# A decoder layer of sparse attention mixers: the indexer in pairs of heads inside the first mixer's products, and the conditioning in blocks of columns

## Chip, cores and metric

One core of a Trainium2 chip runs the whole kernel. The metric is the device time in microseconds; the kernel before took 1008.26 us (median of three runs, 1006.06 to 1008.35). All data is float32.

## The reference, cut to what matters

The layer has 512 tokens of width 1024. What the change touches is the beginning: conditioning of the input by the vector c, one wide projection, and the scores of the indexer, which choose the keys of the first sparse attention.

```python
ada = (c @ w_ada[l] + b_ada[l])[:, None, :]
sh1, sc1, g1, sh2, sc2, g2 = jnp.split(ada, N_ADA, axis=-1)
h = x * (1.0 + sc1) + sh1
proj = h @ w_in[l]
q, k, v, qi, ki, wi, fl = jnp.split(proj, split_at, axis=-1)
...
# indexer: 8 heads of 64
rel = jax.nn.relu(jnp.einsum('bthd,bsd->bths', qib, ki))
score = jnp.einsum('bths,bth->bts', rel, wib) * (IDX_DIM ** -0.5)
score = jnp.where(key_pos[None, None, :] <= t[None, :, None], score, -jnp.inf)
_, sel = lax.top_k(score, k_top)          # k_top = 128
...
# four attention mixers, each gated, projected and summed
gate = jax.nn.sigmoid(h @ w_merge_gate[l, m])
term = gate * (o.reshape(B, S, MIX_WIDTH) @ w_branch[l, m])
```

After the mixers come an output projection, a layer norm, and a mixture of 16 experts; the change leaves them alone.

## The kernel before

Every engine has one instruction stream, ordered by hand and tied to the others by counting semaphores. A product `h @ w` is made in chunks of 128 output columns. A chunk of weights (512 KB, rows of 512 B) is loaded into one of four slots of `raw`; ScalarE rounds it into `whi` (`high`, L893); GpSimd writes the rest, `raw - whi`, into `wlo`, which shares its place with `raw` (`low`, L1489); h is held in the same way as `h_hi` and `h_lo`. TensorE then runs eight steps of k with three matmuls each (`split_product`, L577 to L579), 24 in all, into one of two banks `pj`, and ScalarE evicts it.

The start runs in stages. SP loads the first two conditioning components (8 MB, shift and scale) in eight pieces of 1 MB, the tokens between them, then three narrow slices of `w_in` into `w_x`, four query chunks of the indexer, two further conditioning rows, and the masks (L369 to L391). VectorE sums the conditioning rows weighted by c into `ada_sum`, shift first and then scale, sixteen operations of 1024 columns (L1077). TensorE turns the sums into columns (`columns`, L537, 16 matmuls) after seven of the eight transpositions of x (`turn_x`, L550). ScalarE makes the eight blocks of `h32` (L887), VectorE first their high parts (L1088) and then their low parts (L1091). TensorE makes the narrow product (keys of the indexer, head weights, forget gate; L566), then the four query chunks (L582 to L585), whose results ScalarE copies to `qiT` (L906) between further chunk splits. The forget gate needs an exponential and a logarithm on ScalarE (L901, L903).

Then comes the indexer, alone: 24 heads one by one (three query tiles of 256, 384 and 512 keys, eight heads each). TensorE multiplies (L597) into two alternating banks, ScalarE applies relu (L914) into two alternating buffers `logit`, VectorE adds with the head's weight (L1123, L1126).

Each of four mixers then has 16 chunks. Six of them (v, q, k) are a plain run of products, then eight gate chunks are laid by halves among the attention steps of eight pairs of heads (`scores`, `turn`, `values`), and two chunks hold the branch weights. Attention scores are made for two heads at once, on two halves of the rows, 256 keys at a time (L641). VectorE runs the top-k of one query tile (`topk`, sixteen rounds over 512 wide rows) at the start of each of the mixers one to three, and the fourth mixer uses all three. GpSimd adds the bias tables of the heads (`table`, L1512; in the fourth mixer L1519 and L1521) between its chunk splits, behind chunks 2, 3, 9 and 10. SP loads chunk j when the product of chunk j - 4 is done, with row loads and conditioning loads between (`turn_loads`).

## Time and profile before

| what | value |
|---|---|
| median of three runs | 1008.26 us |
| profiled execution | 1008.45 us, span 1006.6 us |
| TensorE matmul busy | 894.7 us, 89% of the span, 4015 records |
| VectorE busy | 562.0 us, 56% |
| ScalarE busy | 436.3 us, 43% |
| GpSimd busy | 325.1 us, 32% |
| mean granted TensorE clock | 0.938 of full |
| moved by DMA | 221.40 MB, mean 220 GB/s |
| chain that ended last | TensorE 67%, issue 10%, GpSimd 8%, VectorE 7%, DMA 3%, ScalarE 3% |

The chain follows what ended last back from the last instruction, step by step. A row of an engine's order of time merges neighbours of one kind, and in brackets says how long the engine was idle before and what released it.

### The profile page before, as it was taken

To read this page: it belongs to the slowest core of one execution; us is meant where nothing else is said; L and a number is where in the kernel's file an instruction comes from. 1 tells how busy PE (TensorE), PEld (TensorE's weight loads), DVE (VectorE), ACT (ScalarE), POOL (GpSimd) and SP (SyncE) were. 2 spreads that over 40 slices of the span, in tenths; PEclk is the share of its full clock that TensorE was granted. 3 is DMA by queue.
4 is the path that set the end of the run, shared out by engine and by line. 5 is a ranking of instruction groups with operands and counts; after the bars stand their busy time and mean duration, and the time that the engine had idled before them with its cause. 6 is when DMAs were issued, how large, how long until landed. Compare 5 with 4: busy or idle time off the path is not lost.

```text
span 1006.6 us, 11651 instructions
## 1 busy us (share of the span) xinstructions
PE 894.7 (89%) x4015; PEld 649.5 (65%) x4015; DVE 562.0 (56%) x951; ACT 436.3 (43%) x718; POOL 325.1 (32%) x192
## 2 busy tenths in 40 slices
PE   1798999999999999999999996189999999999950
PEld 0574777787778877787776554166676676677620
DVE  4735854558454954412443456646766766666527
ACT  0324344543545254624452111456666666756411
POOL 0241435476446736484545012510000000000066
PEclk9786899999999999999999997589999999999985
DMA  8940246435552656434645716659999999999352
GB/s 349 290 127 22 72 150 232 154 104 165 179 198 83 177 162 218 130 112 151 210 139 199 258 78 216 244 207 327 384 383 385 383 378 387 388 371 375 118 184 108
DMA packets 131880, 221.40 MB, mean 220 GB/s; under 512 B 8608, under 2 KB 70388, under 8 KB 131592
## 3 DMA queue, kind: packets, MB, share of 16 engines
q1 hardware_dynamic: 124792, 195.83, 56.4%
q10 hardware_dynamic: 4752, 16.78, 4.2%
q0 software_dynamic: 2304, 8.39, 2.3%
q8 instruction: 18, 0.29, 0.1%
q14 instruction: 14, 0.11, 0.0%
HBM read 206.01 MB, written 23.15 MB: 228 GB/s over the span
## 4 chain that ended last, share of the span: by engine, by line
PE 67%; issue 10%; POOL 8%; DVE 7%; DMA 3%; ACT 3%; SPq 0%; POOLq 0%; DVEq 0%; ACTq 0%
PE bank L843 11%; PE bank L577 7%; PE bank L579 6%; PE bank L578 6%; PE bank L815 6%; PE bank L817 6%; PE bank L816 6%; PE bank L719 6%; PE bank L597 2%; POOL arena L1512 2%; DMA arena<-in_w_ada 2%; POOL wlo L1489 2%; PE bank L664 2%; PE bank L805 2%; POOL arena L1521 1%
## 5 line engine op out<-in xcount | busy, mean ns | idle before, releaser
L1489 POOL TENSOR_TENSOR wlo<-arena,whi 128x1024 fp32r<-128x1024 f32 x68 | 163.6, 2410 | 268.0 <-ACT whi L893 268.0
L577 PE MATMUL bank<-h_hi,whi 128*128 128x512 f32 x480 | 193.5, 403 | 5.2 <-DVE h_lo L1091 2.1
L579 PE MATMUL bank<-h_hi,wlo 128*128 128x512 f32 x480 | 188.8, 393 | 0.0
L578 PE MATMUL bank<-h_lo,whi 128*128 128x512 f32 x480 | 188.7, 393 | 0.0
L843 PE MATMUL bank<-arena,bc 128*128 128x512 f32 x256 | 114.3, 600 | 0.8 <-DVE bc L1401 0.8
L577 PEld LDWEIGHTS bank<-h_hi,whi 128*128 128x128 f32 x480 | 91.4, 190 | 27.5 <-issue 5.8
L1577 POOL DMA_INDIRECT arena<-y_slots,slot_i x8 | 7.6, 956 | 304.3 <-DMA y_slots<-soft 302.4
L579 PEld LDWEIGHTS bank<-h_hi,wlo 128*128 128x128 f32 x480 | 91.2, 190 | 19.7
L578 PEld LDWEIGHTS bank<-h_lo,whi 128*128 128x128 f32 x480 | 91.5, 191 | 17.7
L817 PE MATMUL bank<-w_lo,hs_hi 128*128 128x512 f32 x256 | 101.2, 395 | 0.0
L1174 DVE CUSTOM_DVE_ANT_0 soft<-bank,arena 128x128 f32<-128x128 f32 (+3 forms) x64 | 28.7, 486 | 121.8 <-issue 121.7
L987 ACT ACTIVATE w_hi_u<-arena 128x1024 fp32r<-128x1024 f32 x64 | 62.5, 1048 | 71.3 <-PE bank L817 64.4
L843 PEld LDWEIGHTS bank<-arena,bc 128*128 128x128 f32 x256 | 48.0, 192 | 55.8 <-issue 54.7
L1387 DVE TENSOR_TENSOR w_lo<-arena,w_hi_u 128x1024 fp32r<-128x1024 f32 x64 | 76.9, 1244 | 10.0 <-ACT w_hi_u L987 10.0
L942 ACT ACTIVATE soft<-soft,npeak 128x128 f32<-128x128 f32 (+3 forms) x64 | 35.5, 556 | 98.2 <-DVE npeak L1177 98.1
L1387 DVE TENSOR_TENSOR w_lo<-arena,w_hi_g 128x1024 fp32r<-128x1024 f32 x64 | 75.0, 1215 | 1.2 <-ACT w_hi_g L987 1.2
L893 ACT ACTIVATE whi<-arena 128x1024 fp32r<-128x1024 f32 x68 | 70.9, 1050 | 0.0
L929 ACT ACTIVATE bc<-bank 128x512 f32<-128x512 f32 x32 | 18.7, 597 | 116.0 <-PE bank L579 116.0
L987 ACT ACTIVATE w_hi_g<-arena 128x1024 fp32r<-128x1024 f32 x64 | 62.2, 1042 | 9.2 <-DVE most_i L1349 9.2
L1392 DVE TENSOR_TENSOR hs_lo<-bc,hs_hi 128x1024 fp32r<-128x1024 f32 x16 | 19.8, 1239 | 76.1 <-ACT hs_hi L997 76.1
L815 PE MATMUL bank<-w_hi_g,hs_hi 128*128 128x512 f32 x128 | 52.9, 413 | 6.6 <-DVE hs_lo L1392 5.6
L719 PE MATMUL bank<-arena,mixedT 128*128 128x512 f32 x128 | 56.5, 594 | 2.2 <-issue 2.2
(187 smaller groups left out, 1497.0 us busy)
## 6 DMA issues: line engine op xcount, KB each, us to landing
arena<-in_w_exp_gate SPq DMA_DIRECT2D x16, 2048.0 KB, 10.7
arena<-in_w_exp_up SPq DMA_DIRECT2D x16, 2048.0 KB, 10.3
arena<-in_w_exp_down SPq DMA_DIRECT2D x16, 2048.0 KB, 10.2
arena<-in_w_ada SPq DMA_DIRECT2D x32, 512.0 KB, 4.8
arena<-in_w_merge_gate SPq DMA_DIRECT2D x32, 512.0 KB, 3.8
arena<-in_w_in SPq DMA_DIRECT2D x28, 512.0 KB, 4.0
arena<-row_bias SPq DMA_DIRECT2D x16, 640.0 KB, 5.3
arena<-in_w_ada SPq DMA_DIRECT2D x8, 1024.0 KB, 12.3
```

The source lines that it names most:

```text
L577: pe.matmul(ps[:], whi[:, slot, k, :], h_hi[:, k, :], start=(k == 0), stop=False)
L578: pe.matmul(ps[:], whi[:, slot, k, :], h_lo[:, k, :], start=False, stop=False)
L579: mm = pe.matmul(ps[:], wlo[:, slot, k, :], h_hi[:, k, :], start=False, stop=(k == KC - 1))
L719: mm = pe.matmul(ps[:], mixedT[:, k, t * P:t * P + P], w_o[:, half, k, :], start=(k == 0), stop=(k == KC - 1))
L815: pe.matmul(ps[:], hs_hi[slot][:, k, :], w_hi[:, u, cut], start=(k == 0), stop=False)
L816: pe.matmul(ps[:], hs_lo[slot][:, k, :], w_hi[:, u, cut], start=False, stop=False)
L817: mm = pe.matmul(ps[:], hs_hi[slot][:, k, :], w_lo[slot][:, 4 * which + u, cut], start=False, stop=(k == KC - 1))
L843: mm = pe.matmul(banks[6 + half][:], sel_hidT[:, f, :], w_ed[slot][:, f, 512 * half:512 * half + 512], start=(f == 0), stop=(f == FC - 1))
L893: act.activation(whi[:, j % RING], raw[:, j % RING], ACT.Copy).then_inc(hi_r, 1)
L987: act.activation((w_hi_g, w_hi_u)[which][:, u, :], src[:, 2 * u:2 * u + 2, :].rearrange("p k n -> p (k n)"), ACT.Copy).then_inc(w_hi_r, 1)
L1387: dve.tensor_tensor(w_lo[slot][:, 4 * which + u, :], src[:, 2 * u:2 * u + 2, :].rearrange("p k n -> p (k n)"), (w_hi_g, w_hi_u)[which][:, ...
L1489: pool.tensor_tensor(wlo[:, slot], raw[:, slot], whi[:, slot].bitcast(F32), ALU.subtract).then_inc(lo_r, 1)
```

## The change

The conditioning is made in three blocks of columns instead of two components: columns 0 to 511, 512 to 767 and 768 to 1023 of shift and scale together. Blocks 0, 1, 2 are loaded in eight pieces each (512 KB with rows of 2 KB, then 256 KB with rows of 1 KB), summed (eight operations each, 1024 or 512 wide), turned to columns and applied separately. The products that need h at once, the narrow one and the four query chunks, are accumulated block by block: the query chunks get buffers of their own for both parts (`qi_hi`, `qi_lo`) and four banks of their own, so all four stay open. The masks are loaded after the query chunks. For the last two blocks ScalarE makes the high parts of h.

The indexer takes two heads at a time, in the form of the attention scores. Its twelve pairs are placed inside the six plain products of the first mixer, one in the middle and one at the end of each; ScalarE evicts two heads in one operation from the double bank `sc_both`. The first mixer is therefore written out ahead of the loop on TensorE and ScalarE, and VectorE's mixers are all written out. Top-k moves from mixers one to three to mixers two to four, with each tile's own width (512, 384, 256), and the fourth mixer's first two bias tables stand behind chunk 5.

```diff
-XT_BANKS = [0, 1, 2, 4, 5, 6, 7, 1]
+XT_BANKS = [1, 2, 6, 7, 1, 2, 1, 2]
+BLOCKS = ((0, 4), (4, 6), (6, 8))
...
-        ada1_w = part(0, 64).rearrange("p (m k n) -> p m k n", m=2, k=KC)
+        ada1_w = [part(at, 2 * kb).rearrange("p (k m n) -> p k m n", k=KC, m=2)
+                  for at, kb in ((0, 16), (16, 8), (32, 8))]
...
                  nc.alloc_sbuf_tensor_at("hs_lo1", [P, KC, P], F32R, offset=bc_at)]
+        qi_hi = [nc.alloc_sbuf_tensor_at(f"qi_hi{i}", [P, KC, P], F32R,
+                                         offset=mask_at + 4096 * i if i < 3 else arena_at + 52 * 1024) for i in range(CH0)]
+        qi_lo = [nc.alloc_sbuf_tensor_at(f"qi_lo{i}", [P, KC, P], F32R, offset=bc_at + 4096 * i) for i in range(CH0)]
...
+        sc_both = ctx.enter_context(nc.psum_tensor("sc_both", [P, 2, 512], F32))
+        banks += [sc_both[:, 0], sc_both[:, 1]]
...
+            def ada1_load(b, i):
+                first, stop = BLOCKS[b]
+                for m in range(2):
+                    src = w_ada[:, 2 * i:2 * i + 2, m * D + P * first:m * D + P * stop]
+                    sp.dma_start(ada1_w[b][:, 2 * i:2 * i + 2, m], src).then_inc(ada1_in[b][i], 16)
+
+            for i in range(KC // 2):
+                ada1_load(0, i)
             sp.dma_start(tokens[:], x_dram).then_inc(x_in, 16)
...
+            for i in range(CH0):
+                sp.wait_ge(ada1_s, i + 1)
                 raw_load(i, w_in[:, :, OFF_QI + P * i:OFF_QI + P * i + P])
...
+            for b in (1, 2):
+                for i in range(KC // 2):
+                    ada1_load(b, i)
+            sp.dma_start(rows_dram[0:2], a["alibi"][1:3]).then_inc(rows_out, 16)
+            sp.dma_start(rows_dram[3], a["alibi"][0]).then_inc(rows_out, 16)
+            for j in range(RING):
+                sp.wait_ge(lo_r, j + 1)
+                chunk_load(j, 1)
+            sp.wait_ge(ada1_s, 2 * KC)
             ada_load(2, 0)
             ada_load(2, 1)
...
-            sp.dma_start(rows_dram[0:2], a["alibi"][1:3]).then_inc(rows_out, 16)
-            sp.dma_start(rows_dram[3], a["alibi"][0]).then_inc(rows_out, 16)
+            sp.wait_ge(ada1_s, 3 * KC)
+            sp.wait_ge(rows_out, 32)
+            row_load(0, 0)
+            row_load(0, 1)
             sp.wait_ge(pj_free[0], 1)
...
             for i in range(ST):
                 sp.dma_start(rows_dram[2, :, OFF[i]:OFF[i + 1]], fgs[:, 2, 0:P * i + P]).then_inc(forget_out, 16)
-
-            for j in range(RING):
-                sp.wait_ge(pj_full, 3 + j)
-                chunk_load(j, 1)
+            sp.wait_ge(qi_full, CH0)
+            sp.dma_start(mask_t[:], a["masks"].rearrange("m p n -> p m n")).then_inc(masks_in, 16)
...
+                    if j == (5 if step else 7):
                         sp.wait_ge(bias_r, 4 * n + 1)
                         row_load(n, 2)
-                    if j == 6:
+                    if j == (6 if step else 8):
                         sp.wait_ge(bias_r, 4 * n + 2)
...
+                    pe.wait_ge(h_ready, k - 3 if k < 6 else k - 1)
                 for t in range(ST):
...
+            def ada1_columns(b):
+
+                first, stop = BLOCKS[b]
...
+                mm.then_inc(ada1_c, 1)
...
+            def x_product(b):
+
+                for k in range(*BLOCKS[b]):
+                    pe.wait_ge(h_ready, k + 1)
+                    mm = pe.matmul(pj[0][0:ROWS_X, :], w_x[:, k, :], h32[:, k, :], start=(k == 0), stop=(k == KC - 1))
+                return mm
...
+            def qi_product(i, b):
+
+                pe.wait_ge(lo_r, i + 1)
+                for k in range(*BLOCKS[b]):
+                    pe.wait_ge(h_lo_r, k + 1)
+                    ps = banks[4 + i]
+                    pe.matmul(ps[:], qi_hi[i][:, k, :], h_hi[:, k, :], start=(k == 0), stop=False)
+                    pe.matmul(ps[:], qi_hi[i][:, k, :], h_lo[:, k, :], start=False, stop=False)
+                    mm = pe.matmul(ps[:], qi_lo[i][:, k, :], h_hi[:, k, :], start=False, stop=(k == KC - 1))
+                return mm
+
...
-                mm = pe.matmul(pj[0][0:ROWS_X, :], w_x[:, k, :], h32[:, k, :], start=(k == 0), stop=(k == KC - 1))
-            mm.then_inc(pj_full, 1)
+            x_product(0)
+            for i in range(CH0):
+                if i == CH0 - 1:
+                    ada1_columns(1)
+                qi_product(i, 0)
+            x_product(1)
+            turn_x(6)
+            turn_x(7)
+            for i in range(CH0):
+                if i == CH0 - 1:
+                    ada1_columns(2)
+                qi_product(i, 1)
+            x_product(2).then_inc(pj_full, 1)
+            qi_product(0, 2).then_inc(qi_full, 1)
+            qi_product(1, 2).then_inc(qi_full, 1)
             pe.wait_ge(pj_free[0], 1)
             for t in range(ST):
                 mm = pe.transpose(pj[1][:, t * NX:t * NX + NX], soft[ROW_F:ROWS_X, 5, t * P:t * P + P],
                                   eye[ROW_F:ROWS_X, ROW_F:ROWS_X])
             mm.then_inc(pj_full, 1)
+            qi_product(2, 2).then_inc(qi_full, 1)
+            qi_product(3, 2).then_inc(qi_full, 1)
 
...
+            def index_pair(m):
+
+                i, pair = m // (IH // 2) + 1, m % (IH // 2)
+                if m == 0:
+                    pe.wait_ge(qi_out, CH0)
+                    pe.wait_ge(ki_in, 32)
+                    pe.wait_ge(ada1_r, len(BLOCKS))
+                else:
+                    pe.wait_ge(ix_relu, m)
+                w = P * i + P
+                for at in range(0, w, 256):
+                    end = min(at + 256, w)
+                    for b in range(2):
+                        lo = DH * b
+                        mm = pe.matmul(sc_ps[b][:, at:end], qiT[lo:lo + DH, pair, i * P:i * P + P],
+                                       kiT[lo:lo + DH, at:end], start=True, stop=True)
+                mm.then_inc(ix_full, 1)
+
...
                     pe.wait_ge(lo_r, CHN * n + CH0 + j + 1)
-                    split_product(ps, j % RING).then_inc(pj_full, 1)
+                    if indexer:
+                        split_product(ps, j % RING, range(KC // 2))
+                        index_pair(2 * j)
+                        split_product(ps, j % RING, range(KC // 2, KC)).then_inc(pj_full, 1)
+                        index_pair(2 * j + 1)
+                    else:
...
+            def h_block(b):
+                act.wait_ge(ada1_r, b + 1)
+                for k in range(*BLOCKS[b]):
+                    act.wait_ge(xt_full, k + 1)
+                    act.activation(h32[:, k, :], banks[XT_BANKS[k]][:], ACT.Identity, bias=ada_c[:, 0, k:k + 1],
+                                   scale=ada_c[:, 1, k:k + 1]).then_inc(h_ready, 1)
+                    if b:
+                        act.wait_ge(h_ready, k + 1)
+                        act.activation(h_hi[:, k, :], h32[:, k, :], ACT.Copy).then_inc(h_hi_late, 1)
 
...
-            high(0, 1)
+            h_block(0)
+            for i in range(CH0):
+                act.wait_ge(raw_in[i], 16)
+                act.activation(qi_hi[i][:], raw[:, i], ACT.Copy).then_inc(hi_r, 1)
+            h_block(1)
+            h_block(2)
+            high(CH0, 0)
...
+            def index_relu(m):
+                w = P * (m // (IH // 2) + 1) + P
+                act.wait_ge(ix_full, m + 1)
+                if m >= 2:
+                    act.wait_ge(ix_acc, 2 * m - 2)
+                act.activation((logit, prob)[m % 2][:, :, 0:w], sc_both[:, :, 0:w], ACT.Relu).then_inc(ix_relu, 1)
...
+            def ada1_of(b):
+                first, stop = BLOCKS[b]
+                dve.wait_ge(ada1_c, b + 1)
+                dve.tensor_tensor(ada_c[:, 0, first:stop], sc_ps[1][:, first:stop], cols[:, 8 + first:8 + stop], ALU.add)
+                dve.scalar_tensor_tensor(out=ada_c[:, 1, first:stop], in0=sc_ps[1][:, 8 + first:8 + stop], scalar=1.0,
+                                         in1=cols[:, 16 + first:16 + stop], op0=ALU.add, op1=ALU.add).then_inc(ada1_r, 1)
+
...
+            ada1_part(1, range(KC))
+            ada1_part(2, range(KC // 2))
+            ada1_of(1)
+            h_lower(4)
+            h_lower(5)
+            ada1_part(2, range(KC // 2, KC))
+            ada1_of(2)
+            h_lower(6)
+            h_lower(7)
...
-                        dve.scalar_tensor_tensor(out=score[:, i - 1, 0:w], in0=logit[:, n % 2, 0:w], scalar=wi,
+                        dve.scalar_tensor_tensor(out=score[:, i - 1, 0:w], in0=part_of, scalar=wi,
                                                  in1=score[:, i - 1, 0:w], op0=ALU.mult, op1=ALU.add).then_inc(ix_acc, 1)
                     n += 1
                 dve.wait_ge(ix_acc, n)
...
+                w = P * i + P
+                dve.wait_ge(ix_mask, i)
+                dve.tensor_copy(work[:, 0:w], score[:, i - 1, 0:w]).then_inc(topk_step, 1)
+                for s in range(TOPK // 8):
...
 
-            with dve.Fori(0, 3) as n:
-                topk(n)
+            mixer(0)
+            for n in range(1, MIXERS):
+                topk(ST - n)
                 mixer(n)
-            mixer(3)
 
...
+            for i in range(CH0):
+                pool.wait_ge(hi_r, i + 1)
+                pool.tensor_tensor(qi_lo[i][:], raw[:, i], qi_hi[i][:].bitcast(F32), ALU.subtract).then_inc(lo_r, 1)
+            low(CH0, 0)
+            low(CH0 + 1, 1)
+            pool.wait_ge(pj_full, 1)
+            pool.wait_ge(h_lo_r, KC)
+            pool.memset(mixedT[:], 0.0).then_inc(mixed_zero, 1)
...
+                    if j == 0:
+                        pool.wait_ge(masks_in, 16)
+                        pool.wait_ge(forget_out, 16 * ST)
...
+                behind = (5, 5, 9, 10) if indexer else (2, 3, 9, 10)
                 for j in range(2, CHN if indexer else CHN + 1):
                     low(CHN * n + CH0 + j, j)
-                    if j in (2, 3, 9, 10):
-                        table((2, 3, 9, 10).index(j))
+                    for head in range(HPM):
+                        if behind[head] == j:
+                            table(head)
```

## Rows read from the trace of the kernel before

**Rows 1.** Chain of waits, first 300 us: start us, us, what.
```profile
5.58 19.76 DMA arena<-in_w_ada
...
33.64 3.59 PE bank L537 x16
37.53 5.46 ACT mixedT L887 x8
...
43.45 9.12 DVE h_lo L1091 x8
...
82.09 23.23 PE bank L597 x40
105.33 0.72 PE bank L577
...
140.02 0.24 PE bank L579
```

**Rows 2.** Stretches of 5 us: busy by engine, granted clock, DMA share, GB/s.
```profile
60.00:65.00 5.00, 5.00 (x23) 4.13 (x22) 0.00 (x0) 1.66 (x2) 2.10 (x1) 1.00 0.41 111
...
85.00:90.00 5.00, 5.00 (x11) 2.31 (x10) 2.63 (x6) 2.06 (x6) 0.00 (x0) 0.50 0.00 0
```

**Rows 3.** SP's queue in order of time: start us, us, issues.
```profile
14.11 16.19 SPq L378 DMA_DIRECT2D soft<-in_w_in  x3
...
31.16 3.95 SPq L341 DMA_DIRECT2D arena<-in_w_in  x4
```

**Rows 4.** Transfers: 14 to 26 us; fortieths of 30 to 38 us; issues until 110 us.
```profile
DMA packets 1263, 4.92 MB, mean 410 GB/s; under 512 B 62, under 2 KB 62, under 8 KB 1263
...
GB/s 287 247 185 113 30 39 39 44 25 25 8 74 95 87 169 264 302 351 346 340 346 346 341 335 292 294 292 289 294 292 287 289 292 289 292 289 287 289 287 292
...
kiT<-soft SPq DMA_DIRECT2D x2, 128.0 KB, 2.3
```

**Rows 5.** Order of time of the first 110 us: start us, us, engine, line.
```profile
22.92 2.79 PE L550 MATMUL bank<-eye,tokens 128*128 128x128 f32 x12 [19.11 <-DMA tokens<-in_x]
...
39.94 9.46 PE L566 MATMUL bank<-mixedT,soft 128*104 128x512 f32 x16
...
44.01 5.59 POOL L1489 TENSOR_TENSOR wlo<-arena,whi 128x1024 fp32r<-128x1024 f32 x2 [42.31 <-ACT whi L893]
...
54.80 1.28 ACT L903 ACT_TABLE_LOAD   x1
...
97.72 0.75 DVE L1126 SCALAR_TENSOR_TENSOR arena<-soft,wi_t,arena 128x512 f32<-128x512 f32 x1 [0.35 <-ACT soft L914]
...
109.33 0.69 DVE L1140 MAX8 best<-arena 128x8 f32<-128x512 f32 x1
```

**Rows 6.** Line of the low parts of h: ns min/median/max, first and last start.
```profile
L1091 DVE TENSOR_TENSOR h_lo<-mixedT,h_hi x8: 677/681/2835, 43.4 to 51.9; 128x512 fp32r<-128x512 f32 x8
```

**Rows 7.** Order of time of ScalarE within the first mixer's products.
```profile
118.53 0.60 ACT L929 ACTIVATE bc<-bank 128x512 f32<-128x512 f32 x1 [3.89 <-PE bank L579]
119.02 1.05 ACT L893 ACTIVATE whi<-arena 128x1024 fp32r<-128x1024 f32 x1
123.97 0.60 ACT L929 ACTIVATE bc<-bank 128x512 f32<-128x512 f32 x1 [3.89 <-PE bank L579]
```

**Rows 8.** Chain of waits, 205 to 560 us: attention scores, 128, 384 and 512 keys.
```profile
250.78 0.45 PE bank L641 x4
...
292.09 0.85 PE bank L641 x8
...
299.37 1.06 PE bank L641 x8
```

**Rows 9.** Order of time in the fourth mixer: GpSimd 420 to 560 us, VectorE's first logits.
```profile
445.06 2.97 POOL L1521 TENSOR_TENSOR arena<-arena 128x256 f32<-128x256 f32 x3
...
458.62 2.39 POOL L1489 TENSOR_TENSOR wlo<-arena,whi 128x1024 fp32r<-128x1024 f32 x1 [2.54 <-ACT whi L893]
...
469.66 0.28 DVE L1174 CUSTOM_DVE_ANT_0 soft<-bank,arena 128x128 f32<-128x128 f32 x1 [33.73 <-issue]
```

177 lines of the change are left out of this document (67 added, 110 removed).

## The prediction

> **What bounds the kernel now.** I read first the page's slices, then the chain of waits of the first 300 us, then the stretches of 5 us, then each engine's own order of time, and last the transfers. The chain of the start [rows 1] is a line of stages that hardly overlap: the 8 MB of conditioning weights arrive and are summed on VectorE until 33.6; TensorE turns the sums into columns; ScalarE makes eight blocks of h; VectorE makes their low parts (9.12 us); from 52.6 TensorE runs the four indexer query chunks, until 77.3; and from 78 to 105.3 come the 24 indexer heads, 23.23 us of them in one unbroken piece of the chain. The first mixer's own products start only at 105.3 and end at 140.26. The stretches show what TensorE was doing meanwhile: during the indexer heads it ran at a granted clock of 0.50, the lower of its two levels, 1.2 GHz, with about eleven matmuls in 5 us, while from 60 to 65 it held 1.00 (2.4 GHz) and ran 23 [rows 2]. So the first 105 us are latency, and from the first mixer on TensorE is the bound: a chunk product comes every 5.44 us, as ScalarE's evictions show (118.53, then 123.97) [rows 7]. The change touches the first 140 us, and a little of the fourth mixer. All that lies between and behind has the same instructions.
>
> **Start-up: when can the first mixer begin?** I rebuild the clock of the start from durations above, and call the start of the first mixer's products T0 (105.3 before).
> Transfers. In a backlog of 4 KB rows the engines moved 410 GB/s; of 512 B rows (the query chunks) 290, with up to 346 at their start [rows 4]. Block 0 is now 4.2 MB and the tokens 2.1 MB. With the stream running from about 4.6 us they are in at about 4.6 + 6.3/0.41 = 20, against 10.5 MB and some 29 us before; the first transposes, which waited for the tokens until 22.92 [rows 5], move to about 20.5. The narrow loads behind them (ki, gate and head weights) blocked the queue for 16.19 us, because it was full, and the query chunks were issued from 31.16 [rows 3]. Full by the same amount, it frees about 10 us earlier (4.2 MB less ahead), so the query chunks are issued from 21 and flow from 23 to 30 (2.1 MB at 300 GB/s). Blocks 1 and 2 follow, 4.2 MB in rows of 1 KB. No row of this kind stands in the trace; the bounds are 290 (12 + 2.5 us) and 410 GB/s (10.2 us), and I take 350, between the two nearest, so 12 us: block 1 is in at about 36, half of block 2 at 39, all of it at 42, plus some 2 us until the engine sees it (a 128 KB transfer took 2.3 us in all [rows 4]).
> Engines. Block 0's eight sums keep up with their arrival and end near 17, its columns near 18.5, h of the first four blocks near 24.3 (0.68 us each, from 5.46/8 [rows 1]). The narrow product takes four steps of 0.43 to 0.86 us (before: sixteen records, 9.46 us, waits in it [rows 5]). The query chunk is split by ScalarE (1.05 us [rows 7]) and GpSimd (2.8 us beside VectorE [rows 5], 2.39 alone [rows 9]); GpSimd paces this part: low parts at about 30, 32, 35 and 37. Twelve matmuls take 2.7 us at the higher clock and 5.1 at the lower, so TensorE ends the four partial products of block 0 at 42 to 44.
> Block 1 is the knot. VectorE's order puts half of block 2's sums before it reads block 1's columns: 39 + 2 + two sums of 0.75 us (a 512-wide multiply-add [rows 5]) gives 42.3. ScalarE then makes h and its high part for two blocks (4 x 0.65, to 44.9), VectorE the low parts (0.68 us each when GpSimd is quiet [rows 6], to 45.6) and then the last four sums (to 48.7). TensorE has in this time the narrow product, two turns of x and three partial products (to 50.8), then the columns of block 2. That gives conditioning at 51.7, h of the last two blocks at 52.4 and 53.7, the last low part at 55.0. Then follow twenty-four matmuls of block 2 at 0.227 us (5.4 us), delayed by the narrow product's eviction, which stands behind two chunk splits on ScalarE (2 x 1.05 us [rows 7]): its transposes come at 57.2, and the last two query chunks end at 60.5. **T0 = 60.5**, 44.8 us earlier. Bounds: 55 if the 1 KB rows run at 410 and nothing queues; 71 if TensorE stays at its lower clock for the last 48 query matmuls (0.2 us each).
>
> **Indexer inside the products.** Removed: the serial 28 us from 77.3 to 105.3. Added to TensorE: twelve pairs. The attention scores have the same form, two heads on two halves of the rows, 256 keys at a time: four records 0.45 us (128 keys), eight records 0.85 us (384) and 1.06 us (512) [rows 8]. For 256 keys I take half of 1.06. Sum: 4 x (0.53 + 0.85 + 1.06) = 9.8 us. The products themselves: 6 x 5.44 = 32.7 us. Before they took 35.0, since the first ten ran at the lower clock after the slow indexer (105.33 takes 0.72 [rows 1]); that comes back. Is a pair covered? After a product ScalarE evicts (0.60), splits the next chunk (1.05 [rows 7]) and evicts the pair (1.05 at most): 2.7 us, against one pair and half a product on TensorE, 3.2 to 3.8 us. VectorE adds two heads at 0.5 to 0.75 us a pair, 1.5 us at most in slots of 3.3 us or more. So it is covered with half a microsecond to spare. The first pair is not: ScalarE reaches the query evictions only after the forget gate's exponential, a table load of 1.28 us [rows 5] and the logarithm, so the first pair can go at about 64, 0.8 us late. Phase: 32.7 + 9.8 + 0.8 = 43.3 us against 35.0. Here the trace shows a lock: low parts of h took 0.68 us in the middle, but 2.84 us where GpSimd was subtracting, 2.8 us long [rows 5, 6]. VectorE's head sums read two tiles, so each may be held by one GpSimd operation of 2.4 us. This costs nothing in my sum, as a delay of 2.4 + 1.5 us still ends before the buffer is wanted two pairs later.
> The Trainium skill (SBUF — State Buffer, "Who interferes with whom") says that a VectorE operation with two SBUF inputs and a GpSimd operation that reads SBUF exclude each other for a whole instruction. By it GpSimd's splits would be held too, and a chain of held operations could reach TensorE; that is the second rival. The trace agrees as far as the 2.84 us go.
>
> **Top-k moved.** It was hidden under the products of mixers 1 to 3; now it lies under those of mixers 2 to 4, narrower each time. VectorE was idle for 33.73 us there in the fourth [rows 9]. A top-k is sixteen rounds of a maximum (0.69 us at 512 wide [rows 5]) and a replacement of about the same length, with issue some 24 us; half as wide, 16 to 24 us. Cost 0. If the cover were gone it would be those 16 to 24 us.
> **Tables of the fourth mixer.** Both first tables stand behind the sixth chunk's split instead of the third's and fourth's. That split ended at 461.0 and a table takes 3.4 us (a narrow part, estimated at 0.4, and 2.97 [rows 9]): ready at 467.9, wanted at 469.7. The next split then ends near 470.3, where TensorE wants it at 469.6. I take 0.7 us; bounds 0 and 3. The row loads on the SP queue move behind chunks 7 and 8, and what queues there (chunk 8) is wanted 12 us later: 0.
> **Masks, alibi rows, one memset, order on SP and GpSimd.** The masks (2 MB) are loaded when the query chunks are done, at 60.5, in by 68, while GpSimd wants them after the third split, at 69, and VectorE much later. Cost 0 to 1.5, I take 0. If late, the low parts queued behind that table on GpSimd would hold TensorE by as much. Unrolled loops: 0, bounds -1 to +2.
>
> **Sum.** -44.8 (start) + 8.3 (43.3 - 35.0) + 0.7 = -35.8 us. The profiled execution took 1008.45 us, its span being 1006.6; the median of the three runs is 1008.26, 0.2 below it. 1008.45 - 35.8 = 972.65, against the median 972.5. I forecast **972.5 us**.
>
> **Rivals.**
> 1. *The start is late by transfers* (chance 0.18). Against the change speaks that pieces of 256 KB with rows of 1 KB replace pieces of 1 MB with rows of 4 KB; the 290 GB/s of 512 B rows speak for some of it, the still full queue against more. With 200 GB/s in blocks 1 and 2 (+9 us) and 290 in block 0 (+4): T0 = 73.5, and 985.5 us.
> The Trainium skill (DMA: Bandwidth & Descriptors, "Measured (HBM→SBUF, 128 partitions, SWDGE, issued from GpSimd)") advises transfers of 1 MiB and more for three quarters of the peak and lists 138 GB/s at 64 KB. An estimate by it for 256 KB would lie well under 341 GB/s, and so on this rival's side; the trace's 512 KB pieces at 290 to 346 GB/s agree in direction, one transfer behind the other.
> 2. *Pairs pace TensorE* (0.08). The chain matmul, eviction, two sums, each held by GpSimd, ends last in every pair. The most it can be is that the indexer costs what it did, 28 us instead of 10.6: +17, 990 us. For it: the lock. Against it: two buffers and a whole half product between pairs.
> 3. *The start is better* (0.08): T0 = 55 or below by the lower bound of the transfers, no late first pair: 966 us.
> 4. *Slower than before* (0.03). One mechanism: the gaps around partial products and pairs leave TensorE at 1.2 GHz from the query chunks to the end of the first mixer's products, as it was from 85 to 90 [rows 2]. Then 96 query and 144 product matmuls cost 0.2 us more each (48 us) and the pairs twice (9.8): 1030 us. It decides from 36 us, about 180 matmuls at the lower level. Against it: between 60 and 65 the products held 1.00 with the same gaps at evictions.
> 5. *The change does not do what it says* (0.01): the first mixer waits for the same last input, 1008 us.
>
> **From cases to numbers.** The forecast has 0.62, with its own range 966 to 979 (T0 55.5 to 66, tables 0 to 1.5). With rivals 1 and 3 partly taken in, 0.8 or more lies between 964 and 987. About 0.3% (3 us) is what a measurement of this kernel can tell from no change. Faster by more than that: 0.96; within: 0.01; slower: 0.03.
>
> **What would show it.** The first matmul of the mixer's first product near 60 (right: start-up); the six products ending near 104, with granted clock 1.00 and no piece of TensorE idle over 0.5 us but before the first pair (right: pairs covered); idle of TensorE ended by ScalarE's pair evictions (rival 2); the last conditioning sum waiting for its transfer past 47 (rival 1); attention stages still 65.6 us; the first logits of the fourth mixer delayed by under 1 us. I am wrong if the products' phase exceeds 48 us or T0 is beyond 71.

## The result, and the profile after

| | before | after |
|---|---|---|
| median of four runs | 1007.16 us | 989.38 us (987.79 to 990.37) |
| profiled execution, span | 1008.45, 1006.6 us | 989.75, 987.7 us |
| mean granted TensorE clock | 0.938 | 0.952 |

The ratio is 0.9822, with an interval of 0.9807 to 0.9837. The change is faster by 17.8 us, half of the 35.8 us forecast, and 989.38 lies 2.4 us above the range. The page of the changed kernel begins:

```profile
span 987.7 us, 11562 instructions
...
PEclk9999999999999999999999996599999999999975
```

Each digit is the granted clock of a fortieth of the span (24.7 us), and 9 stands for 0.9 or more. It now stays there until the router; in the page of before the second to fifth were 7, 8, 6 and 8. Two shorter dips hide in these slices, as the stretches of 5 us below show. The chain of waits of the first 130 us (start us, us, what), to be held against [rows 1]:

```profile
33.20 2.70 DVE soft L1144
35.99 2.70 DVE soft L1144
38.79 0.76 DVE soft L1144
...
62.86 2.77 DVE arena L1184
...
69.51 1.28 ACT L968
...
71.45 2.07 ACT bc L971 x4
73.57 1.22 PE sc_both L645 x4
...
117.28 0.47 issue
117.75 1.05 ACT whi L952
118.80 0.92 ACT soft L977
119.75 2.05 DVE arena L1213
```

Seven sums of block 1 are one shape (L1144), and two of them take 2.70 us, the others 0.76. Then comes the forget gate (L1184 to L968, with an operation of 3.20 us at L1186 between them), then the query copies (L971), and the first pair (L645) at 73.57. The long bar of the indexer, 23.23 us in [rows 1], is gone; what is new is a queue of small things. VectorE's and GpSimd's own orders of time show what the long operations shared their time with:

```profile
32.39 0.70 DVE L1147 TENSOR_SCALAR soft<-arena,cols 128x512 f32<-128x512 f32 x1 [1.85 <-DMA arena<-in_w_ada]
33.20 9.76 DVE L1144 SCALAR_TENSOR_TENSOR soft<-arena,cols,soft 128x512 f32<-128x512 f32 x7
...
61.52 1.30 DVE L1182 TENSOR_SCALAR arena<-soft,b_f 4x512 f32<-4x512 f32 x1 [1.69 <-ACT soft L963]
62.86 2.77 DVE L1184 SCALAR_TENSOR_TENSOR arena<-arena 4x512 f32<-4x512 f32 x1
65.56 3.27 DVE L1186 TENSOR_SCALAR arena<-arena 4x512 f32<-4x512 f32 x1
```

```profile
27.57 10.57 POOL L1582 TENSOR_TENSOR qi_lo<-arena,qi_hi 128x1024 fp32r<-128x1024 f32 x4 [25.86 <-ACT qi_hi L957]
60.13 4.95 POOL L1578 TENSOR_TENSOR wlo<-arena,whi 128x1024 fp32r<-128x1024 f32 x2 [22.00 <-ACT whi L952]
65.03 3.51 POOL L1587 MEMSET mixedT<- 128x4096 f32 x1
```

The operation at 62.86 ends (65.63) just after GpSimd's second subtraction (65.08), and the one at 65.56 (68.83) just after its memset (68.54), though both cover only four rows of 512 elements. TensorE's order of time and the stretches of 5 us (busy by engine, granted clock, DMA share, GB/s) show what that costs:

```profile
43.01 1.33 PE L574 MATMUL sc_both<-ones,soft 128*128 128x1 f32 x8 [4.30 <-DVE soft L1144]
...
73.57 1.22 PE L645 MATMUL sc_both<-kiT,bc 64*128 64x256 f32 x4 [5.16 <-ACT bc L971]
79.07 0.70 PE L645 MATMUL sc_both<-kiT,bc 64*128 64x256 f32 x4
82.66 0.70 PE L645 MATMUL sc_both<-kiT,bc 64*128 64x256 f32 x4
86.26 0.70 PE L645 MATMUL sc_both<-kiT,bc 64*128 64x256 f32 x4
...
93.67 0.92 PE L645 MATMUL sc_both<-kiT,bc 64*128 64x256 f32 x8
97.49 0.92 PE L645 MATMUL sc_both<-kiT,bc 64*128 64x256 f32 x8
...
109.14 1.14 PE L645 MATMUL sc_both<-kiT,bc 64*128 64x256 f32 x8
113.14 1.13 PE L645 MATMUL sc_both<-kiT,bc 64*128 64x256 f32 x8
```

```profile
30.00:35.00 5.00, 5.00 (x23) 4.02 (x22) 3.04 (x3) 1.21 (x2) 5.00 (x2) 1.00 1.10 345
...
45.00:50.00 5.00, 5.00 (x15) 3.25 (x15) 2.75 (x7) 2.71 (x4) 0.00 (x0) 0.80 1.18 312
...
70.00:75.00 5.00, 1.43 (x5) 0.79 (x6) 2.80 (x4) 3.64 (x7) 0.00 (x0) 0.59 0.00 0
75.00:80.00 5.00, 5.00 (x17) 3.55 (x18) 0.84 (x2) 1.23 (x3) 0.00 (x0) 0.72 0.64 190
```

TensorE idles twice. It waits 4.30 us for VectorE's last sum of block 1, and the mean granted clock from 45 to 50 is 0.80. It waits 5.16 us for the query copies before the first pair; the clock sinks to a mean of 0.59 from 70 to 75, and the first pair takes 1.22 us where later ones of its width take 0.70.

### The profile page after: what moved, and what is told of

It is laid out like the page before. It is cut to its first block, busy times and chain, and to the rows that moved or that the text cites. A ratio compares the mean times of both kernels' runs of the same rounds, so it can differ in the third digit from the quotient of the medians.

```text
span 987.7 us, 11562 instructions
## 1 busy us (share of the span) xinstructions
PE 879.8 (89%) x4047; PEld 643.1 (65%) x4047; DVE 568.0 (58%) x958; ACT 436.7 (44%) x710; POOL 325.9 (33%) x191
## 4 chain that ended last, share of the span: by engine, by line
PE 61%; DVE 12%; issue 10%; POOL 8%; ACT 4%; SPq 3%; DMA 2%; POOLq 0%; DVEq 0%; ACTq 0%
PE bank L898 11%; PE bank L774 6%; PE sc_both L870 6%; PE sc_both L872 6%; PE sc_both L871 6%; PE bank L626 4%; PE bank L628 4%; PE bank L627 4%; DVE arena L1231 2%; POOL arena L1605 2%; DVE best L1229 2%; POOL wlo L1578 2%; PE bank L718 2%; PE bank L860 2%; PE bank L747 1%
## 5 line engine op out<-in xcount | busy, mean ns | idle before, releaser
L1578 POOL TENSOR_TENSOR wlo<-arena,whi 128x1024 fp32r<-128x1024 f32 x64 | 153.4, 2400 | 221.0 <-ACT whi L952 221.0
L626 PE MATMUL bank<-h_hi,whi 128*128 128x512 f32 x448 | 180.8, 403 | 3.1 <-POOL wlo L1578 2.1
L628 PE MATMUL bank<-h_hi,wlo 128*128 128x512 f32 x448 | 175.4, 391 | 0.0
L627 PE MATMUL bank<-h_lo,whi 128*128 128x512 f32 x448 | 175.2, 391 | 0.0
L872 PE MATMUL sc_both<-w_lo,hs_hi 128*128 128x512 f32 x256 | 101.1, 395 | 0.0
L626 PEld LDWEIGHTS bank<-h_hi,whi 128*128 128x128 f32 x448 | 84.5, 189 | 25.0 <-issue 6.9
L628 PEld LDWEIGHTS bank<-h_hi,wlo 128*128 128x128 f32 x448 | 84.4, 188 | 18.2
L627 PEld LDWEIGHTS bank<-h_lo,whi 128*128 128x128 f32 x448 | 84.7, 189 | 16.0
L1263 DVE CUSTOM_DVE_ANT_0 soft<-sc_both,arena 128x128 f32<-128x128 f32 (+3 forms) x64 | 28.7, 487 | 90.5 <-issue 90.4
L870 PE MATMUL sc_both<-w_hi_g,hs_hi 128*128 128x512 f32 x128 | 52.7, 412 | 6.5 <-DVE hs_lo L1481 5.5
```

The lines of the kernel that those rows point to most:

```text
L626: pe.matmul(ps[:], whi[:, slot, k, :], h_hi[:, k, :], start=(k == 0), stop=False)
L627: pe.matmul(ps[:], whi[:, slot, k, :], h_lo[:, k, :], start=False, stop=False)
L628: mm = pe.matmul(ps[:], wlo[:, slot, k, :], h_hi[:, k, :], start=False, stop=(k == KC - 1))
L870: pe.matmul(ps[:], hs_hi[slot][:, k, :], w_hi[:, u, cut], start=(k == 0), stop=False)
L872: mm = pe.matmul(ps[:], hs_hi[slot][:, k, :], w_lo[slot][:, 4 * which + u, cut], start=False, stop=(k == KC - 1))
L1578: pool.tensor_tensor(wlo[:, slot], raw[:, slot], whi[:, slot].bitcast(F32), ALU.subtract).then_inc(lo_r, 1)
```

## The experiments

All ratios are against the kernel before on the same chip. Versions a to d, f to i and k to n ran on three chips, where the kernel before took 1006.55, 1007.28 and 1006.88 us; between these groups, and against the changed kernel (0.9822), ratios are compared. Small letters name the versions; f is built on a and b, g on f, h and i on g, k and l on i, m on l; the others on the changed kernel.

**Which wait holds the first pair?** My theory was what I call the lock: a VectorE operation that meets one of GpSimd stands still until that ends. The rival was the order of ScalarE alone, which copies the query chunks only behind the forget gate. Version a copies the four query chunks ahead of the gate's exponential and logarithm:

```diff
+            for i in range(CH0):
+                act.wait_ge(qi_full, i + 1)
+                act.activation(qiT[:, i, :], banks[4 + i][:], ACT.Copy).then_inc(qi_out, 1)
             act.wait_ge(fg_step, 3)
             act.activation(fgs[:, 1, :], fgs[:, 1, :], ACT.Exp, scale=-1.0).then_inc(fg_ln, 1)
...
-            for i in range(CH0):
-                act.wait_ge(qi_full, i + 1)
-                act.activation(qiT[:, i, :], banks[4 + i][:], ACT.Copy).then_inc(qi_out, 1)
```

> The changed kernel, with ScalarE copying the four query chunks before the forget gate's exponential and logarithm. Order theory: the first pair came 5.2 us late only because the query copies stood behind the forget gate, which VectorE finished at 68.9 in place of about 63. Then TensorE's idle time before the first pair (5.2 us) falls under 1 us, the granted clock stays 1.00 (worth some 2.4 us more), the fourth product step is not interrupted, and the time falls by 5 to 8 us, to 981 to 985. Transfer theory (the indexer keys or chunks land late and would hold the pair anyway): idle stays over 3 us and the time within 2 us of 989.4. The start of the first product stays at 65.5 in both.

Measured 986.92 us (984.33 to 988.96), 0.9809 [0.9793, 0.9826]. By the ratios that is 1.3 us under the changed kernel, inside the two intervals, and not the 5 to 8 us expected; what the edit did is read from the trace. The first pair came at 68.28, 5.3 us sooner, without a stall. But the masks stand on SP's queue behind the forget gate's rows, which are no earlier, and the chain of this version now runs through them:

```profile
77.82 7.37 DMA mask_t<-in_masks
...
88.63 2.66 POOL wlo L1578
```

GpSimd waited for the masks with a weight split queued behind; the end of the phase, the step of the chain ahead of its last chunk split, came only 1.6 us sooner (115.71 against 117.28). So the order was one cause of the late first pair, and most of what it gave was taken by the next wait.

Version b has GpSimd's memset wait until the gate's three first operations are done:

```diff
+            pool.wait_ge(fg_step, 3)
             pool.memset(mixedT[:], 0.0).then_inc(mixed_zero, 1)
```

> The changed kernel, with GpSimd's 3.5 us clearing of mixedT held back until VectorE has done its three short forget-gate operations. Lock theory: these took 7.3 us (61.5 to 68.9) in place of 1.5 because three GpSimd operations held them; with the clearing out of the way the third takes under 0.6 us, the exponential starts near 65.9 in place of 68.9, the first pair comes about 3 us earlier, and the time is 986 to 987. If the slow operations have another cause (narrow tiles of four partitions, operand waits), the third still takes 3 us and nothing changes.

Measured 987.08 us (985.75 to 987.41), 0.98 [0.9783, 0.9816]. VectorE's order of time:

```profile
65.59 0.41 DVE L1186 TENSOR_SCALAR arena<-arena 4x512 f32<-4x512 f32 x1
```

The same operation at the same time takes 0.41 us instead of 3.27, and the first pair moves from 73.57 to 70.75. Nothing else of that operation was changed, so the lock is shown for a memset too. Version c takes GpSimd's long work out of block 1's sums: the low parts of the query weights are left out of the query products, and one element stands for each.

```diff
-                pool.tensor_tensor(qi_lo[i][:], raw[:, i], qi_hi[i][:].bitcast(F32), ALU.subtract).then_inc(lo_r, 1)
+                pool.tensor_tensor(qi_lo[i][:, 0, 0:1], raw[:, i, 0, 0:1], qi_hi[i][:, 0, 0:1].bitcast(F32), ALU.subtract).then_inc(lo_r, 1)
```

> The changed kernel, where GpSimd makes only one element of each query chunk's low part, and TensorE's third matmul of each step reads the high part again: the low parts of the query weights are left out, all else is as it was. Lock theory: two of block 1's sums on VectorE were held 2.7 us each by these subtractions and one low part of h too; without them block 1's eight sums take 6.5 us from 32.4 on, end at 39 in place of 42.9, and the first product begins about 4 us earlier (61.5), the time is 984 to 987. Transfer theory: the sums would have waited for their rows anyway; they then end at 41 or later, with idle time ended by transfers, and less than 2 us is won.

Measured 984.76 us (984.2 to 985.27), 0.9783 [0.9766, 0.9799].

```profile
32.75 5.93 DVE L1144 SCALAR_TENSOR_TENSOR soft<-arena,cols,soft 128x512 f32<-128x512 f32 x7
```

Seven sums take 5.93 us and not 9.76, TensorE waits 0.21 us for the last of them where it waited 4.30, the granted clock from 40 to 50 is 1.00, and the mixer's first product begins at 61.21 instead of 65.53. The first pair still waits 5.16 us and also comes 4.3 us sooner. So the lock at block 1's sums costs the start 4.3 us.

**Where does the gain come from?** Version d makes all twelve pairs in a row ahead of the first mixer, on TensorE and ScalarE, and leaves the blocks as they are:

```diff
-            mixer(0, indexer=True)
+            for m in range(IPAIRS):
+                index_pair(m)
+            mixer(0)
...
```

> One part undone: all twelve pairs run one after the other between the query chunks and the first mixer's products, none inside them. Each pair then shows its chain of matmul, eviction and two sums. Embedding theory: the pairs cost their chain, about 1.6 to 2.7 us each at the lower clock level, 22 to 28 us in all, where inside the products they cost 12 to 13; the time is 998 to 1004, so most of the gain from the indexer comes from the place, not from the pairing. Pairing theory: two heads at a time suffice, the serial pairs take 14 to 16 us and the time is within 4 us of 989.4.

Measured 1007.99 us, 1.0011 [1.0002, 1.0021]: slower than either theory had it, and no gain at all. TensorE's order of time and one stretch:

```profile
75.96 1.22 PE L645 MATMUL sc_both<-kiT,bc 64*128 64x256 f32 x4 [0.70 <-ACT soft L979]
...
101.56 2.08 PE L645 MATMUL sc_both<-kiT,bc 64*128 64x256 f32 x8 [1.12 <-ACT soft L979]
```

```profile
90.00:95.00 5.00, 3.13 (x16) 1.85 (x12) 2.15 (x5) 1.72 (x2) 0.00 (x0) 0.50 0.00 0
```

Alone, each pair waits for ScalarE, the granted clock is 0.50 from 70 to 105, and the twelve take 29.6 us (74.04 to 103.64). The query products end at 66.2, 11 us sooner than before, but the first pair then waits 7.86 us for the query copies, and the pairs take 1.6 us more than the 24 heads did (28.0): the first mixer begins at 103.57, against 105.33 before. In this profile 1.7 us more are lost far behind, at the output projection (below). Version d keeps the blocks, the pairing and the moved top-k. Version n is the other half: the pairs inside the products, the conditioning in one block.

```diff
-BLOCKS = ((0, 4), (4, 6), (6, 8))
+BLOCKS = ((0, 8),)
...
-            x_product(0)
-            for i in range(CH0):
-                if i == CH0 - 1:
-                    ada1_columns(1)
-                qi_product(i, 0)
...
+            x_product(0).then_inc(pj_full, 1)
+            qi_product(0, 0).then_inc(qi_full, 1)
```

> The changed kernel with its conditioning in one block of 1024 columns: the same sums, columns, h and low parts, but the narrow and the query products only when all of it is there; the pairs stay inside the first mixer's products. By the forecast's own steps the query products (96 matmuls at 0.227 us, 22 us) then begin after the last h near 50 and end near 74 to 77, against 65.5 with three blocks. But the forget gate, the table load and the memset run under these products, and the first pair is not held 5.2 us: theory, the blocks are worth only 2 to 6 us of the change as it was made, 991 to 995. Rival: the late first pair stays, or the clock sinks in the gap, and the blocks are worth 10 us or more: 1000 or above.

Measured 988.54 us (987.47 to 993.84), 0.9833 [0.9808, 0.9858]: the same as the change with its blocks, better than I expected. Stretch and TensorE's order of time:

```profile
70.00:75.00 5.00, 5.00 (x24) 4.14 (x23) 0.98 (x2) 0.60 (x1) 0.00 (x0) 1.00 0.15 24
```

```profile
76.21 0.70 PE L632 MATMUL sc_both<-kiT,bc 64*128 64x256 f32 x4
...
117.88 1.13 PE L632 MATMUL sc_both<-kiT,bc 64*128 64x256 f32 x8
```

Its mixer begins at 73.40, 7.9 us after the changed kernel's 65.53. But the gate, the table load and the memset run under unbroken query products, the clock stays at 1.00 from 25 to 120 us, and the first pair waits for nothing. The last pair comes at 117.88 against 117.15. As the change was made, its blocks bought 7.9 us and lost 7.2 of them, nearly all to the idle gap before the first pair (5.16 us) and the clock behind it (1.9 us, worked out below).

**Can the blocks be made to pay?** Version f is a and b with the masks ahead of the gate's rows on SP:

```diff
+            sp.wait_ge(qi_full, CH0)
+            sp.dma_start(mask_t[:], a["masks"].rearrange("m p n -> p m n")).then_inc(masks_in, 16)
             sp.wait_ge(fg_step, 7)
             for i in range(ST):
                 sp.dma_start(rows_dram[2, :, OFF[i]:OFF[i + 1]], fgs[:, 2, 0:P * i + P]).then_inc(forget_out, 16)
-            sp.wait_ge(qi_full, CH0)
-            sp.dma_start(mask_t[:], a["masks"].rearrange("m p n -> p m n")).then_inc(masks_in, 16)
```

> The changed kernel with three orders put right: query copies before the forget gate on ScalarE, the clearing of mixedT held back, and the masks issued on SP before the forget rows. In the run with the copies alone the first pair came 5.3 us earlier, but the masks, queued behind the forget rows, landed at 85.2 and GpSimd's splits behind the table held TensorE. Queue theory: with the masks ahead they land near 73, nothing holds the products, the six products end near 112 and the time is 982 to 984. If instead the loss at 85 to 89 came from VectorE's held sums (the scores' additions), it stays and the time is 985 to 987.

Measured 982.19 us, 0.975 [0.9732, 0.9767]; the end of the phase, by the same step of the chain, came at 111.55, 5.7 us sooner than in the changed kernel, close to what was expected. Version g cuts the six GpSimd subtractions of the start into quarters:

```diff
-                pool.tensor_tensor(qi_lo[i][:], raw[:, i], qi_hi[i][:].bitcast(F32), ALU.subtract).then_inc(lo_r, 1)
+                for part_at in range(0, KC, 2):
+                    ins = pool.tensor_tensor(qi_lo[i][:, part_at:part_at + 2], raw[:, i, part_at:part_at + 2],
+                                             qi_hi[i][:, part_at:part_at + 2].bitcast(F32), ALU.subtract)
+                ins.then_inc(lo_r, 1)
...
```

> The one before, with GpSimd's six subtractions of the start (four query chunks, first two chunks of the first mixer) cut into four pieces each. Lock theory: a VectorE operation is then held 0.7 us at most, not 2.7; block 1's sums end at 39 to 41 in place of 42.9, the forget operations are done 1 to 2 us sooner, first product at 62 to 63.5, and the time is 979 to 981. If the pieces' own overhead or a lock kept from piece to piece eats it, block 1's sums end at 42 or later and the time is that of the one before.

Measured 979.05 us, 0.9721 [0.9705, 0.9738]. The orders of time of VectorE and of GpSimd:

```profile
33.30 7.88 DVE L1144 SCALAR_TENSOR_TENSOR soft<-arena,cols,soft 128x512 f32<-128x512 f32 x7
```

```profile
27.51 15.12 POOL L1583 TENSOR_TENSOR qi_lo<-arena,qi_hi 128x256 fp32r<-128x256 f32 x16 [25.81 <-ACT qi_hi L957]
```

The sums win 1.9 us, the subtractions lose 4.6 (15.12 against 10.57), and the median fell by 3.1 us. The profiles of f and g differ by more than the lock. In f's profile the mixer begins at 66.94, 1.4 us later than in the changed kernel, though f's edits all lie behind the stage where they part: after the same wait for the last sum (4.45 us in f, 4.30 there) the granted clock was 0.75 and 0.57 in the stretches from 40 to 50, where the changed kernel had 0.86 and 0.80. In g TensorE's longest wait there is 1.55 us, the clock stays at 1.00, and the mixer begins at 63.59. That is 1.9 us sooner than in the changed kernel, and 3.35 sooner than in f. Version i has VectorE read block 1's columns before the first half of block 2's sums:

```diff
             ada1_part(1, range(KC))
-            ada1_part(2, range(KC // 2))
             ada1_of(1)
+            ada1_part(2, range(KC // 2))
```

> The one with pieces, and VectorE reading block 1's columns before the first half of block 2's sums instead of after. If that order is the knot, h of block 1 comes about 2 us earlier and the first product 1 to 2 us earlier; if the last block's transfers or sums set the end, block 2's columns come at the same time and nothing changes (within 0.5 us in the profile).

Measured 977.20 us (976.63 to 979.04), 0.9711 [0.9694, 0.9727]. Block 1's conditioning is read at 42.31 (g: 44.80), block 2's at 53.05 (54.15), and all behind is 1.1 us sooner. The intervals of g and i overlap, so this gain is read from the trace alone.

**What does a pair cost?** In version k nine of twelve pairs are 64 keys wide on TensorE (their other scores are left out); ScalarE and VectorE work as before.

```diff
-                for at in range(0, w, 256):
-                    end = min(at + 256, w)
+                for at in (range(0, w, 256) if pair == 0 else (0,)):
+                    end = min(at + 256, w) if pair == 0 else 64
```

> The score matmuls of 9 of the 12 pairs are only 64 keys wide (the other scores are left out of the indexer); the first pair of each query tile stays whole, all the rest is as in the version with block 1's columns first (977.2 us). If a pair costs only what its columns take to stream, the nine pairs shrink from 3 x (0.53 + 0.85 + 1.06) = 7.3 us to nine times two matmuls of about 0.06, and the time falls by 6 us, to 971. If each pair also has a fixed cost for the change of operand type there and back (my rival, 0.25 to 0.35 us of idle TensorE beside its matmuls), that cost stays in the thin pairs: the distance from one thin pair to the next is 2.72 us of products plus 0.35 to 0.5, and not plus 0.12, and the time falls by only 5 us or less, to 972 to 973.

Measured 974.49 us (971.82 to 975.49), 0.9668 [0.9651, 0.9686], by the ratios 4.3 us under i. TensorE's order of time:

```profile
82.90 0.44 PE L645 MATMUL sc_both<-kiT,bc 64*128 64x64 f32 x4
86.21 0.44 PE L645 MATMUL sc_both<-kiT,bc 64*128 64x64 f32 x4
```

From thin pair to thin pair is 3.31 us. Twelve product matmuls between them take 2.72 (12 x 0.227), so a thin pair costs 0.59 us. The full ones of the changed kernel cost 0.88, 1.10 and 1.28 (distances 3.60, 3.82, 4.00 above). From 256 to 512 keys is 0.40 us, from 64 to 256 0.29: 0.4 us for 256 keys, and an estimated 0.49 us for a pair of no width, by the same line (0.59 less 64/256 of 0.4). The chain of version i shows where a part of this fixed cost stands:

```profile
83.57 0.85 PE sc_both L645 x8
84.42 0.43 PE bank L626
85.08 0.24 PE bank L628
```

The first product matmul after a pair takes 0.43 us instead of 0.23. The change of type between float32 and float32r would fit. The pair's 64 rows instead of 128 don't explain it: in the changed kernel's order of time the first product matmul after a pair is booked at 0.50 us, and the first after block 2's columns, float32 matmuls on all 128 rows, at 0.49 us (55.90), where their neighbours have 0.39 or 0.40. No run changed the type alone, so it isn't shown. The 971 us expected for columns alone wasn't reached; the time itself would not have decided, since with thin pairs the first attention scores wait 1.15 us for ScalarE. The distances do.

**The tail behind the last pair.** In the changed kernel ScalarE splits a chunk (117.75) before it takes the last pair, and VectorE's two sums are held to 2.83 us by the GpSimd split that follows. Two versions tried to get past it. Version h puts each second pair's relu ahead of the chunk split:

```diff
+                    if indexer and u < 6:
+                        index_relu(2 * u + 1)
                     if u < 6:
                         high(at + (u + 2) // RING * RING, u + 2)
-                    if indexer and u < 6:
-                        index_relu(2 * u + 1)
```

> The one with pieces, and ScalarE evicting the second pair of each product before it splits the next chunk. Order theory: the last pair's scores reach VectorE 1.05 us earlier and its first logits come 1 to 3 us earlier (the GpSimd split then starts after the sums have begun), so the time is 1 to 3 us lower than the one before. Rival: the splits come 0.6 to 1 us later and the products wait for their low parts; nothing or a small loss.

Measured 979.27 us, 0.9724 [0.9708, 0.974], against 979.05 for g: no gain, where 1 to 3 us were expected. VectorE's order of time:

```profile
110.44 1.54 DVE L1213 SCALAR_TENSOR_TENSOR arena<-soft,wi_t,arena 128x512 f32<-128x512 f32 x2 [2.47 <-ACT soft L977]
...
112.01 2.37 DVE L1219 TENSOR_TENSOR arena<-arena,mask_t 128x128 f32<-128x128 f32 x1
```

Version l lays both last pairs inside the sixth product:

```diff
+                    if indexer and j == 5:
+                        split_product(ps, j % RING, range(0, 3))
+                        index_pair(2 * j)
+                        split_product(ps, j % RING, range(3, 6))
+                        index_pair(2 * j + 1)
+                        split_product(ps, j % RING, range(6, KC)).then_inc(pj_full, 1)
...
```

> The last two pairs both lie inside the sixth product (after three and after six of its eight steps of k), and ScalarE takes both before it evicts that product. Theory (the tail behind the last pair is relu, two sums, mask and first logits in a row, and the pair is last on TensorE): the last pair ends 0.7 us earlier and its relu does not queue behind a chunk split of 1.05 us, so the first logits come 1 to 2 us earlier than in the version with block 1's columns first (977.2 us): 975.5 to 976.5. Rival (the bias tables and masks that GpSimd adds set the first logits, not the pairs): no change, 977.2.

Measured 977.97 us (976.49 to 979.04), 0.9714 [0.9699, 0.9729]: no different from i, where 1 to 2 us were expected. VectorE's order of time:

```profile
107.93 1.54 DVE L1221 SCALAR_TENSOR_TENSOR arena<-soft,wi_t,arena 128x512 f32<-128x512 f32 x2 [1.79 <-ACT soft L983]
...
110.77 1.71 DVE L1274 TENSOR_SCALAR npeak<-peak 128x2 f32<-128x2 f32 x1
```

Both times the sums go free (1.54 us), and the next operation that meets GpSimd's split is caught: the mask addition (0.29 us in the changed kernel) in h, and in l an operation on two elements a row (0.17 before). In both GpSimd's split runs meanwhile (111.42 to 114.22 in h, 110.07 to 112.46 in l). One victim was exchanged for another, and the time stayed. Version m also puts block 2's columns one partial product sooner:

```diff
-                if i == CH0 - 1:
+                if i == CH0 - 2:
                     ada1_columns(2)
```

> The version with the last pairs inside, and block 2's columns ahead of the third partial product of block 1 instead of the fourth. If block 2's conditioning waits for TensorE to reach the columns, it comes up to 1.3 us (one partial product) earlier and all behind it too: about 974.5. If VectorE's last sums of block 2, or its low parts, come last, TensorE waits at the columns instead, and the time stays or grows by up to 1 us: 976 to 977.

Measured 976.63 us (974.65 to 979.86), 0.9697 [0.9677, 0.9717], which can't be told from i. The columns come 1.3 us sooner (TensorE's order of time), and the narrow product behind them at the same time as in l (54.43):

```profile
50.84 0.95 PE L574 MATMUL sc_both<-ones,soft 128*128 128x1 f32 x8
54.52 1.88 PE L581 MATMUL bank<-mixedT,soft 128*104 128x512 f32 x4
```

TensorE has two partial products between them, so it was itself the bound here. Versions i, l and m, all near 977, are some 11 to 12 us faster than the changed kernel (ratios 0.970 to 0.971 against 0.982) and about 30 us (3%) faster than the one before.

## Why the prediction came out at half the gain

The two sources of the gain were right, an earlier start and pairs hidden in the products. The terms were short by 16.9 us together: the span fell by 18.9 us, not by 35.8. The prediction's own sign was that it is wrong if the products' phase exceeds 48 us; from T0 to the end of the last pair it took 52.7 (65.53 to 118.21).

**T0, forecast 60.5, measured 65.53: +5.0.** The transfers of this step were right. VectorE waited for block 1 once (1.85 us), then never; 256 KB pieces with rows of 1 KB moved 345 GB/s, where I took 350. Rival 1 is refuted. The Trainium skill (DMA: Bandwidth & Descriptors, "Measured (HBM→SBUF, 128 partitions, SWDGE, issued from GpSimd)"), which the prediction put on this rival's side, advises transfers of 1 MiB and more for three quarters of the peak and lists 341 GB/s at 1 MB. This trace doesn't agree for a queue kept full from SP, where 256 KB pieces moved 345. What failed is the price of VectorE's sums: the prediction has it read block 1's columns at 42.3 (its own terms, 39 + 2 + two sums of 0.75, give 42.5), with every sum at its free 0.75 us while GpSimd subtracts, in the very text that named the lock. It read them at 45.84. Two sums at 2.70 us instead of 0.76 make 3.9 us. Version c takes the cause away and wins 4.3 of the 5.0 us at T0, g wins 1.9; the other 0.7 us stay open. (The upper bound of T0, 60.5 + 48 x 0.2, is 70.1 and not 71.)

**First pair, "at about 64, 0.8 us late": 73.57.** T0 carries 5.0 of this, and the rest, 4.6 us, is the step I let pass in a clause: the forget gate's own VectorE operations, 0.4 to 0.7 us when free, took 1.30, 2.77 and 3.27. The rule of the Trainium skill (SBUF — State Buffer, "Who interferes with whom") that I used covers them: an operation with two inputs there contends with a GpSimd operation that reads, and tensor_scalar, where it runs in a two-port mode, with any. The trace agrees, with 2.77 us beside the subtraction and 3.27 beside the memset; in which mode the tensor_scalar ran no run shows. I took from it a lock for the head sums alone, and said "This costs nothing in my sum". Version b moves the memset and the first pair comes 2.8 us sooner; in g, with the subtractions in quarters, the operation of 2.77 takes 1.10. The lock alone would not have reached the pair: with the copies ahead of the gate (a) it waits for nothing, though the three operations stay held.

**Pairs, "Sum: 9.8 us": 13.0** (4 x (0.88 + 1.10 + 1.28)). I took the records' durations and left out what a pair does to its neighbour: 0.2 us more for the next product matmul, and the rest of the 0.49 us that k shows. From the first pair's start to the last's end version i takes 42.7 us (65.31 to 108.04) against 39.8 in my terms, +2.9; the changed kernel takes 44.6, and the other 1.9 is the clock after the idle gap (0.59 and 0.72 from 70 to 80, 1.00 in a and in i). I had a low clock only as rival 4, for the whole phase; here it came in a small dose behind a gap of 5.16 us. Rival 2 (eviction and sums pace TensorE) didn't occur: no pair after the first is waited for.

**The tail, up to the fourth mixer: +1.5.** I had no term for it. The last pair stands at the very end of the phase, with split, relu, two held sums and the mask behind it, one after the other. The reason for which I let held sums cost nothing, that their buffer is wanted only two pairs later, doesn't hold for the last pair, behind which the attention waits: its two sums take 2.83 us, and 1.54 where no split of GpSimd meets them (h, l).

**Right:** the tables of the fourth mixer, forecast 0.7 us: that mixer took 0.5 more (111.08 against 110.57). Top-k there was free: VectorE's idle time before the first logits [rows 9] fell from 33.73 us to

```profile
449.09 0.29 DVE L1263 CUSTOM_DVE_ANT_0 soft<-sc_both,arena 128x128 f32<-128x128 f32 x1 [13.78 <-issue]
```

by 20 us (forecast 16 to 24). Masks at 0 were right only because the pair was late: once it is early (a), they cost what the bound of 1.5 us had been too small for.

The rest of the miss, 1.2 us less the 0.2 that the fourth mixer gave back, lies behind the mixers. The chain of waits before and after has the output projection's first sixteen matmuls behind the same pause of 2.17 us:

```profile
547.94 7.11 PE bank L719 x16
```

```profile
527.88 8.80 PE bank L774 x16
```

The 1.7 us are a lower granted clock (0.91 from 520 to 540; before, 1.00 from 540 to 560), and 0.5 came back behind the router. They are no part of the change: of the fourteen profiled executions of this case only this one and d's show 8.80, and the other twelve, eleven of which have the change, show 7.10 or 7.11. How many of the executions without a profile have them isn't known.

**Which step failed, in one line:** the wait of VectorE for GpSimd was priced at zero for the head sums and left out at block 1's sums and at the forget gate; it is 4.3 us of T0 (c) and the main part of the 4.6 us at the first pair, so some 8.9 of the 16.9 us hang on it, with 1.9 of clock behind them. That one half of the change alone, the blocks without the embedded pairs, is worth nothing (d), and the other alone all of the gain (n), I had not asked at all.

## What to carry over

When work is packed closer, go over each operation of VectorE on the new path with GpSimd's order of time beside it, and price every meeting at what is left of GpSimd's instruction, however small VectorE's own is (0.41 us became 3.27 here). To undo it, shorten or move GpSimd's instruction; moving VectorE's may only change the victim. And of a change in two parts, ask of each what it gives without the other: here the earlier start only moved TensorE's work to where it ran into the gate's latency (n against the changed kernel). And before a difference in a profile is put down to an edit, look whether a stage that the edit leaves alone differs too.

## What I had not expected of the hardware

- A VectorE operation on 4 rows was held 3.27 us by a GpSimd memset, which reads nothing (b: 0.41 us without it), and one on 128x2 elements 1.71 us by a subtraction (l).
- Quartered GpSimd subtractions take 0.95 us each, 3.8 for four, where a whole one beside VectorE takes 2.64 (g, and the changed kernel).
- Two heads at once, but alone, cost a little more than the 24 single heads before: 29.6 us against 28.0, at a granted clock of 0.50 (d). The same pairs inside the products cost 13.0.
- The granted clock after a pause isn't the same in every execution: with the same instructions ahead of it, the stretch from 45 to 50 had 0.80 in the changed kernel and 0.57 in f, and sixteen matmuls behind a pause of 2.17 us took 7.11 us or 8.80.
